# Norm sums as narrow products with tokens on partitions, and a condition row replicated by TensorE

## What was changed

For the norms in `SPREAD` (1, 2 and 7 to 11) the roles in the product are swapped. The squares of one chunk and one block of 128 tokens become the weights, and the moving operand is one column of ones. The sum of a token then stands on that token's partition, one column for each of the two blocks. Between two chunks TensorE runs a 256-column filler whose result nobody reads. Root and reciprocal work on [128, 2]; TensorE then spreads the two columns back to all partitions, by a product of the column broadcast to 128x128 with the identity, and VectorE's scaling reads the reciprocals from PSUM. Norm 2 uses two columns (ones and squared gains divided by 1024), its roots and reciprocals are [128, 4], and it spreads four. Fillers behind the sums are now one (four in norm 2), and two more behind the spread.

At the start one row of the condition is loaded into a cleared tile, TensorE replicates it with a matrix of ones (two products of 512 columns), and ScalarE's Silu reads PSUM; the ones are set by VectorE and no longer loaded. ScalarE does the Silu between the second and the third pair of squares. Filler products with 128 columns stand ahead of the replication (4), behind it (2) and behind norm 0's sums (22). Norms 0, 4, 5 and 6 keep their form.

```diff
-WARM = {1: 9, 2: 9, 7: 8, 8: 8, 9: 8, 10: 8}
+START_WARM = 4, 2, 22
+SPREAD = (1, 2, 7, 8, 9, 10, 11)
+WARM = 1, 2
...
@@ scalar engine
-            act.dma_start(ones, ins["consts"][:, 0:P]).then_inc(sem("ones_landed"), 16)
-            act.dma_start(cond_rows[:, 0, :], ins["cond_rows"][0]).then_inc(sem("cond_landed"), 16)
+            act.wait_ge(sem("cond_cleared"), 1)
+            act.dma_start(cond_rows[0:1, 0, :], ins["cond_rows"][0, 0:1, :]).then_inc(sem("cond_landed"), 16)
...
-                act.activation(rstd[:, 1, :], unit(u)[:, 0:T], ACT.Sqrt, scale=1.0 / D,
+                sums, root_ = (unit(u)[:, 0:2 * TB:2], roots[:, 0:TB]) if n in SPREAD else (unit(u)[:, 0:T], rstd[:, 1, :])
+                act.activation(root_, sums, ACT.Sqrt, scale=1.0 / D,
                                bias=vec("eps")[:, n > 1:(n > 1) + 1]).then_inc(sem("root_ready"), 1)
...
-            for some in PAIRS_OF:
+            for part, some in enumerate(PAIRS_OF):
+                if part == 2:
+                    act.wait_ge(sem("cond_spread"), 1)
+                    act.activation(cond_rows[:, 0, :], psum[:, 3, :], ACT.Silu).then_inc(sem("cond_ready"), 1)
...
-            act.activation(rstd[:, 1, :], rstd[:, 0, :], ACT.Sqrt).then_inc(sem("root_ready"), 1)
-            act.activation(small[:, T:2 * T], small[:, 0:T], ACT.Sqrt).then_inc(sem("root_ready"), 1)
+            act.activation(roots[:, 2 * TB:4 * TB], roots[:, 0:2 * TB], ACT.Sqrt).then_inc(sem("root_ready"), 2)
...
@@ tensor engine, norm
-                    mm = pe.matmul(unit(u)[:, 0:T], ones, squares[:, k, :], start=(k == 0), stop=(k == DC - 1))
-                    if n == 2:
-                        mm = pe.matmul(unit(u)[:, 512:512 + T], gains2(k // 4)[:, (k % 4) * P:(k % 4 + 1) * P],
-                                       squares[:, k, :], start=(k == 0), stop=(k == DC - 1))
+                    if n in SPREAD:
+                        of = gain_cols[:, k, :] if n == 2 else ones[:, 0:1]
+                        for b in range(TB):
+                            mm = pe.matmul(unit(u)[:, 2 * b:2 * b + (2 if n == 2 else 1)], squares[:, k, b * P:(b + 1) * P],
+                                           of, start=(k == 0 and b == 0), stop=(k == DC - 1), skip_group_check=True)
+                        if k < DC - 1:
+                            keep_warm(unit(u)[:, 512:512 + T], 1)
+                    else:
+                        mm = pe.matmul(unit(u)[:, 0:T], ones, squares[:, k, :], start=(k == 0), stop=(k == DC - 1))
                 mm.then_inc(psum_full, 1)
-                if n == 2:
-                    u = U["ffn0_a0"]
-                    open_unit(pe, u)
-                keep_warm(unit(u), WARM.get(n, 0))
+                if n in SPREAD:
+                    keep_warm(unit(u)[:, 512:512 + T], WARM[0] if n != 2 else 4)
+                    pe.wait_ge(sem("roots_inverted"), SPREAD.index(n) + 1)
+                    for root_ in range(2 if n == 2 else 1):
+                        for b in range(TB):
+                            at = (4 * TB if n == 2 else TB) + TB * root_ + b
+                            mm = pe.matmul(unit(u)[:, 512 + T * root_ + b * P:512 + T * root_ + (b + 1) * P],
+                                           roots[:, at:at + 1].broadcast_to([P, P]), ident,
+                                           start=(root_ == 0 and b == 0), stop=True, skip_group_check=True)
+                    mm.then_inc(sem("root_spread"), 1)
+                    if n < N_NORMS - 1:
+                        keep_warm(unit(u)[:, 0:T], WARM[1])
...
-            pe.wait_ge(sem("ones_landed"), 16)
+            def keep_warm_ones(n):
+                for _ in range(n):
+                    pe.matmul(psum[:, 2, 0:P], ones, ones, start=True, stop=True, skip_group_check=True)
+            pe.wait_ge(sem("ones_ready"), 1)
+            keep_warm_ones(START_WARM[0])
+            pe.wait_ge(sem("cond_landed"), 16)
+            for half in range(2):
+                mm = pe.matmul(psum[:, 3, 512 * half:512 * half + 512], ones,
+                               cond_rows[:, 0, 512 * half:512 * half + 512], start=True, stop=True)
+            mm.then_inc(sem("cond_spread"), 1)
+            keep_warm_ones(START_WARM[1])
             norm(0, hT)
+            keep_warm_ones(START_WARM[2])
...
@@ vector engine
+            dve.memset(cond_rows[:, 0, :], 0.0).then_inc(sem("cond_cleared"), 1)
+            dve.memset(ones, 1.0).then_inc(sem("ones_ready"), 1)
...
             def root(n):
+                if n in SPREAD:
+                    dve.wait_ge(sem("root_ready"), n + 1)
+                    dve.reciprocal(roots[:, TB:2 * TB], roots[:, 0:TB]).then_inc(sem("roots_inverted"), 1)
+                    dve.wait_ge(sem("root_spread"), SPREAD.index(n) + 1)
+                    return
...
-                        last = dve.scalar_tensor_tensor(dst[:, k, :], src[:, k, :], scale[:, k:k + 1], rstd[:, 0, :],
+                        last = dve.scalar_tensor_tensor(dst[:, k, :], src[:, k, :], scale[:, k:k + 1], root_of(n),
...
+                if n in SPREAD:
+                    dve.wait_ge(sem("h_whole"), H_PARTS * (n - 3) + H_PARTS)
+                    dve.sem_inc(psum_free[U[f"norm{n}"] % 4], 1)
...
             def squared_gains():
-                for k in range(DC):
-                    gain = vec("final1")[:, k:k + 1]
-                    last = dve.tensor_scalar(gains2(k // 4)[:, (k % 4) * P:(k % 4 + 1) * P], ones, gain, gain, ALU.mult,
-                                             ALU.mult)
-                link(last)
-                for half in range(2):
-                    last = dve.tensor_scalar(gains2(half), gains2(half), 1.0 / D, None, ALU.mult)
-                link(last)
+                link(dve.memset(gain_cols[:, :, 0:1], 1.0))
+                link(dve.tensor_tensor(gain_cols[:, :, 1], vec("final1"), vec("final1"), ALU.mult))
+                link(dve.tensor_scalar(gain_cols[:, :, 1], gain_cols[:, :, 1], 1.0 / D, None, ALU.mult))
...
@@ vector engine, norm 2
-            dve.wait_ge(sem("root_ready"), 3)
-            link(dve.reciprocal(rstd[:, 0, :], rstd[:, 1, :]))
+            dve.wait_ge(sem("root_ready"), 4)
+            dve.reciprocal(roots[:, 4 * TB:6 * TB], roots[:, 2 * TB:4 * TB]).then_inc(sem("roots_inverted"), 1)
+            dve.wait_ge(sem("root_spread"), SPREAD.index(2) + 1)
...
-            dve.wait_ge(sem("root_ready"), 4)
-            link(dve.reciprocal(small[:, 0:T], small[:, T:2 * T]))
             for k in range(DC):
-                last = dve.scalar_tensor_tensor(xT[:, k, :], xT[:, k, :], vec("final1")[:, k:k + 1], small[:, 0:T],
-                                                ALU.mult, ALU.mult)
+                last = dve.scalar_tensor_tensor(xT[:, k, :], xT[:, k, :], vec("final1")[:, k:k + 1],
+                                                unit(U["norm2"])[:, 512 + T:512 + 2 * T], ALU.mult, ALU.mult)
             link(last)
+            dve.sem_inc(psum_free[U["norm2"] % 4], 1)
```

More of the change, by code:

```diff
@@ L491, in build @@
         cond_rows = sb("cond_rows", [P, 3, D])
+        roots = sb("roots", [P, 16])
+        gain_cols = sb("gain_cols", [P, DC, 2])
         mod_junk = sb("mod_junk", [P, D], BF16)
@@ L560, in build @@
         gateT, b2_rows = area(ARENA - T, T), cond_rows[:, 0, :]
-        def gains2(half):
-            return rstd[:, :, :].rearrange("p a t -> p (a t)") if half == 0 else mod_junk[:, :].bitcast(F32)
         hm = area(4096, FC, T)
@@ L895, in _ @@
             act.wait_ge(sem("x_landed"), 16)
-            for some in PAIRS_OF:
+            for part, some in enumerate(PAIRS_OF):
+                if part == 2:
+                    act.wait_ge(sem("cond_spread"), 1)
+                    act.activation(cond_rows[:, 0, :], psum[:, 3, :], ACT.Silu).then_inc(sem("cond_ready"), 1)
                 some = slice(some[0], some[-1] + 1)
                 act.activation(hT[:, some, :], xT[:, some, :], ACT.Square).then_inc(sem("squares_ready"), 1)
-            act.wait_ge(sem("cond_landed"), 16)
-            act.activation(cond_rows[:, 0, :], cond_rows[:, 0, :], ACT.Silu).then_inc(sem("cond_ready"), 1)
             act.wait_ge(sem("vecs_landed"), 16)
@@ L1490, in keep_warm @@
                 for _ in range(n):
-                    pe.matmul(of[:, 512:512 + T], ones, consts[:, 0:T], start=True, stop=True, skip_group_check=True)
+                    pe.matmul(of, ones, consts[:, 0:T], start=True, stop=True, skip_group_check=True)
             def norm(n, squares, before_last=None):
@@ L1741, in _ @@
             open_unit(pe, u)
-            keep_warm(unit(u), WARM_ROUTER)
+            keep_warm(unit(u)[:, 512:512 + T], WARM_ROUTER)
             pe.wait_ge(sem("mask_ready"), 1)
@@ L2144, in early_lows, with root_of @@
                         sem("early_split"), 1)
+            def root_of(n):
+                return unit(U["norm2" if n == 3 else f"norm{n}"])[:, 512:512 + T] if n in SPREAD or n == 3 else rstd[:, 0, :]
             def root(n):
```

(16 more changed lines are left out.)

## The program it belongs to

```python
def rms_norm(x, g):
    xf = x.astype(jnp.float32)
    y = xf * lax.rsqrt(jnp.mean(xf * xf, axis=-1, keepdims=True) + EPS)
    return (y * g.astype(jnp.float32)).astype(x.dtype)

# first block
cs = jax.nn.silu(c)
mod = cs @ mod_w[l] + mod_b[l]
sh1, sc1, g1, sh2, sc2, g2 = [m[:, None, :] for m in jnp.split(mod, 6, axis=-1)]
h = rms_norm(x, norm1_g[l]) * (1.0 + sc1) + sh1
x = x + g1 * hybrid_mixer(h, ...)
h = rms_norm(x, norm2_g[l]) * (1.0 + sc2) + sh2
x = x + g2 * moe_ffn(h, ...)
x = rms_norm(x, final_g)

# second block: five FFN sublayers (one of them on the context), attention with pooling, a convolution mixer
hn = modulate(rms_norm_2(h, g), m[:, :, base], m[:, :, base + 1])
h = h + 0.5 * m[:, :, base + 2] * swiglu(hn, w13, w2)
...
return rms_norm_2(x, final_g)
```

## Baseline

| what | value |
|---|---|
| median of three runs | 2666.05 us |
| the profiled execution | 2664.03 us |
| its span in the trace | 2662.2 us |
| TensorE products busy | 2606.1 us (98%) |
| VectorE busy | 2151.6 us (81%) |
| ScalarE busy | 1627.6 us (61%) |
| DMA, mean over the span | 292 GB/s |
| granted TensorE clock, mean | 0.992 |

### Profiler output for the unedited kernel

How to read it: one execution, slowest core, us unless ns; L and a number is a source line. 1 busy time by engine, 2 the same in 40 slices (tenths; PEclk the granted TensorE clock), 3 DMA queues, 4 the chain that set the end, 5 groups by cost and what they waited for, 6 DMA issues and landing times. The chain is left out here.

```text
span 2662.2 us, 44087 instructions
## 1 busy us (share of the span) xinstructions
PE 2606.1 (98%) x17684; PEld 2392.0 (90%) x17684; DVE 2151.6 (81%) x2050; ACT 1627.6 (61%) x1455; POOL 0.4 (0%) x6
## 2 busy tenths in 40 slices
PE   7999999999999999999999999999999999999998
PEld 6898878888888888888887999999899999999998
DVE  6778789999999999999998888786566867756553
ACT  3355368888888888888885443444454444343542
POOL 0000000000000000000000000000000000000000
PEclk9999999999999999999999999999999999999999
DMA  9843679999999999999996877777337767755551
GB/s 387 307 154 112 255 308 384 396 398 391 400 397 394 397 396 396 395 394 392 398 390 211 296 265 279 285 278 255 127 111 271 295 216 287 291 185 180 170 181 63
DMA packets 160822, 777.70 MB, mean 292 GB/s; under 512 B 12304, under 2 KB 38032, under 8 KB 97456
## 3 DMA queue, kind: packets, MB, share of 16 engines
q1 hardware_dynamic: 156352, 768.68, 75.6%
q10 hardware_dynamic: 4336, 7.07, 0.9%
HBM read 774.66 MB, written 1.05 MB: 291 GB/s over the span
## 5 line engine op out<-in xcount | busy, mean ns | idle before, releaser
L2494 DVE TENSOR_TENSOR w_low<-ring,w_high 128x2048 fp32r<-128x2048 f32 x363 | 809.3, 2285 | 17.6 <-ACT w_high L1049 13.6
L1049 ACT ACTIVATE w_high<-ring 128x2048 fp32r<-128x2048 f32 x363 | 680.3, 1908 | 61.4 <-PE psum L1792 60.9
L1207 ACT ACTIVATE w_high<-ring 128x2048 fp32r<-128x2048 f32 (+1 forms) x207 | 377.1, 1832 | 490.2 <-PE psum L1418 405.9
L2721 DVE TENSOR_TENSOR w_low<-ring,w_high 128x2048 fp32r<-128x2048 f32 (+1 forms) x207 | 450.4, 2187 | 275.5 <-ACT w_high L1207 274.6
L1418 PE MATMUL psum<-h_high,w_low 128*128 128x256 f32 x2080 | 588.7, 283 | 0.0
L1418 PE MATMUL psum<-h_high,w_high 128*128 128x256 f32 x2080 | 582.1, 280 | 2.5 <-DVE w_low L2721 1.3
L1418 PE MATMUL psum<-h_low,w_high 128*128 128x256 f32 x2080 | 583.0, 282 | 0.0
L1418 PEld LDWEIGHTS psum<-h_high,w_high 128*128 128x128 f32 x2080 | 394.7, 190 | 6.1 <-issue 3.0
L1418 PEld LDWEIGHTS psum<-h_high,w_low 128*128 128x128 f32 x2080 | 391.2, 188 | 0.0
L1418 PEld LDWEIGHTS psum<-h_low,w_high 128*128 128x128 f32 x2080 | 390.3, 188 | 0.0
L1792 PE MATMUL psum<-w_high,xg 128*128 128x512 f32 x1056 | 295.7, 402 | 0.0
(11 more groups left out here) (341 smaller groups left out, 3795.0 us busy)
## 6 DMA issues: line engine op xcount, KB each, us to landing
ring<-in_exp_w SPq DMA_DIRECT2D x363, 1024.0 KB, 9.0
ring<-in_ffn_w SPq DMA_DIRECT2D x135, 1024.0 KB, 5.7
ring<-in_mod_w SPq DMA_DIRECT2D x96, 1024.0 KB, 5.7
hT<-in_exp_w SPq DMA_DIRECT2D x33, 1024.0 KB, 9.9
ring<-in_ffn_w SPq DMA_DIRECT2D x40, 768.0 KB, 4.7
ring<-in_w_in SPq DMA_DIRECT2D x24, 1024.0 KB, 7.8
ring<-in_even_w_in SPq DMA_DIRECT2D x12, 1024.0 KB, 6.9
ring<-in_conv_w_in SPq DMA_DIRECT2D x12, 1024.0 KB, 5.0
```

The lines of the kernel that those rows point to most:

```text
L1049: act.activation(high_ap(j, D), slot_ap(PLAN.moe_slot + j), ACT.Copy).then_inc(sem("expert_high_ready" + c.x), 1)
L1207: act.activation(high_ap(m, cols), slot_ap(s, 2, cols), ACT.Copy).then_inc(sem("w_high_ready"), 1)
L2494: dve.tensor_tensor(low_ap(PLAN.moe_slot + j, D), slot_ap(PLAN.moe_slot + j), high_ap(j, D).bitcast(F32), ALU.subtract).then_inc(sem("expe ...
L2721: dve.tensor_tensor(low_ap(s, cols), slot_ap(s, 2, cols), high_ap(m, cols).bitcast(F32), ALU.subtract).then_inc(sem("w_split"), 1)
```

## Forecast, written ahead of the run

TensorE's chain, broken almost only by the norms, was taken as the bound: +10.6 (norms 1, 7 to 11) - 2.1 (norm 2) - 4.1 (start) = +4.4 on 2664.03, 2668.4; with 2.0 to the median, 2670.5. Range 2660 to 2681.

## On the chip

The edit hardly moved the run time (+0.27%).

| | before | after |
|---|---|---|
| median (range, runs) | 2667.18 us (2663.41 to 2670.53, 20) | 2673.32 us (2669.61 to 2679.79, 20) |
| profiled execution | 2664.03 us | 2673.68 us |
| its span | 2662.2 us | 2671.9 us |

The ratio is 1.0027 with a 95% interval of 1.0021 to 1.0033: the change costs 0.27%, some 7 us. Forecast were 2670.5 and a range of 2660 to 2681.

What follows compares the result with a forecast made beforehand.

Steps and rivals of the forecast that it cites:

- The sign and the mechanism: Norms 1, 7 to 11: sums 3.07 us longer, tail 1.30 shorter, +10.6 over six; whole kernel slower by 4.4.
- rival of free narrow products: Sums: weight loading hides under long products, each norm gains 1.73 us, total 2646; chance 0.17.
- Norms 7 to 11: Five norms with tokens on partitions: each +1.77 us, sums 6.54 us instead of 3.47.
- the 7.5 to 8.0 named: Norms 7 to 10: scaling starts 7.5 to 8.0 us after the stage's last product, 6.06 before.
- Reading PSUM: VectorE's scaling after a norm: reading reciprocals from PSUM costs nothing, 478 ns against 0.50 us from SBUF.
- Norm 1: Norm ahead of the MoE part: same shape and price as norms 7 to 11, +1.77 us.
- the clock falls in the sums: Sums of six norms: 3.4 us at half pace cost 1.7 each, +10.2, total 2680.7; chance 0.12.
- the low clock at its start stays as it is: Norm 2, behind the MoE loops: its low clock at the start is unchanged; norm 2's total forecast is -2.1 us.
- The start: Up to z0's end: earlier condition row and full clock end z0 at 49.8 instead of 53.97, -4.1 us.
- The clock part: z0's beginning: 22 fillers behind norm 0 cut idle time from 7.3 to 2 us, giving the full clock level.
- the start gives nothing: Start: row lands at 9.5, slow clock lasts into norm 0; +4.1, total 2674.6; chance 0.13.

Runs made afterwards that it cites:

- e1: Changed kernel without the long filler products between chunks, in every norm of SPREAD; 2656.24 us, ratio to the kernel before 0.9961.
- e9: Changed kernel without long products, narrow products taking 128 equal columns (in norm 2 the column pair 64 times); 2646.93 us, ratio to before 0.9925.
- e3: Changed kernel with norms 1 and 2 back in the old form; 2668.81 us, ratio to the kernel before 1.0007.
- e2: Changed kernel with all norms in their old form, so the new start alone; 2657.14 us, ratio to the kernel before 0.9965.
- e12: The same kernel as e2 (new start, all norms old), timed a second time; 2659.13 us, ratio to the kernel before 0.9971.
- e8: Changed kernel plus four long products ahead of norm 1's sums, in TensorE's idle time; 2672.48 us, ratio to the kernel before 1.0022.
- e11: Changed kernel with 128 columns instead of one in each narrow product, long products kept; 2667.81 us, ratio to the kernel before 1.0007.
- e7: Changed kernel with two long products instead of one between chunks in norms 1 and 2; 2677.70 us, ratio to the kernel before 1.0037.
- e4: Changed kernel with norms 1 and 2 in the old form and no long products in norms 7 to 11; 2657.31 us, ratio to before 0.9966.
- e10: e9 with norms 1 and 2 in the old form; 2652.51 us, ratio to the kernel before 0.9943.

## Afterwards

### Why the prediction was right, and what in it was not

**The sign and the mechanism** held: the 16 narrow products take as long as the eight wide ones, the seven long ones come on top, and the small root and reciprocal don't pay for them. The rival of free narrow products is out: 0.216 us each with one column (e1), 0.224 with 128 (e9). The 25 ns floor that the Trainium skill ("TensorE: Matmul & The Clock Gate", "Back-to-back issue gap") gives for 1 to 64 columns isn't the price here: each of two passes took 0.108 us. That agrees with the same page's section "LDWEIGHTS (loading the stationary operand)", by whose rule a load of 128 weight columns is about 107 ns.

**Norms 7 to 11**: forecast +1.77 each, measured +1.89; the sums were 8 x 0.88 = 7.04 us with the filler behind them, where 6.54 + 0.43 = 6.97 stood in the prediction. The scaling came 7.95 after the first sum product, within the 7.5 to 8.0 named, with 1.00 across these norms. Reading PSUM cost VectorE nothing (0.49 us in the chain, 0.50 before). By the medians (e3 less e2) the five cost 11.7 rather than 9.45; with e12's ratio in place of e2's it is 9.6, so the difference is no more than such medians wander.

**Norm 1** is the step that failed: it was counted as one of six equal norms. In the trace it costs 8.18 instead of 1.77. The rival "the clock falls in the sums" was priced for all six and is true of this one and of norm 2 alone, where TensorE comes out of idleness (1.38 us at norm 1) into a stage of which half the time has one column in flight. It takes both, the idle time and the one-column products: e8 (no idle time) keeps the clock, and so do e3 (wide products behind the same idle time) and e9 and e11 (128 columns behind it). Each is one trace, but together they leave little to chance: in the three with one column behind an idle time (the changed kernel, e1, e7) norm 1 has 13.7, 3.4 and 10.2 us at 0.50, and in the ten with wide or 128-column products it has none. What norm 1 costs in a typical execution is less sure than that it costs more than the others: norms 1 and 2 together are some 5 us by the medians. That the Trainium skill (same page, "What's actually happening") has activity release the throttle agrees; that an engine busy without a gap can lack it is what e1 and e9 add.

**Norm 2**: "the low clock at its start stays as it is" failed in the same way. It was 3.4 us long (1435.1 to 1438.6) and became 13.65. Here too the form decides: the stretch is 10.2 to 17.1 us in the four traces with one column and 3.4 to 6.8 in the ten others. The norm takes 16.14 us instead of 12.07, and the stage behind it is 3.73 shorter, so +0.34 instead of -2.1. Not all of the 3.73 is the change of form: with the norm in its old form behind the new start the stage is already 1.4 to 2.3 shorter than before (e2, e3, e4, e10, e12), which no run explains; the rest, some 1.8, is the second reciprocal and the wait for a low part that are gone. That what the change saves in the norm itself is real shows in e9: 9.82 us.

**The start** was forecast at -4.1 and is -4.8 up to norm 1 in the trace, by other steps than I had named. The row was there at about 7.4, not 6.2, as the start of the replication shows. The replication took 3.78 us where 3.4 stood in the prediction, which had reckoned with half pace; the profile's first record of the clock is later than that, so that half pace is read from durations alone. Silu and reciprocal were at 11.30 and 16.24 instead of 9.7 and 15.25. z0's end, as z1's first product, is 50.5 instead of 49.8 and was 53.6, so z0 gives 3.1 of the 4.8; the prediction took 49.8 against 53.97, the modelled end of z0's last product, and so counted 0.35 too much. The other 1.7 lie between z0 and norm 1, and no run explains them. The clock part was right in the trace, but isn't sure to come (e3, e7, e9, e10). By the medians the start gives 8 to 9 us (e2, e12). The rival "the start gives nothing" is out.

**The sum by the medians**: start -8.8 (e2 and e12), norms 7 to 11 +11.7, norms 1 and 2 +5, together +8, against 0.0027 x 2667 = 7.2 measured. The forecast had -4.1, +8.85 and -0.3. So 4.7 too little gain stood against 2.9 and 5.3 too little loss; the total of 2670.5 came out 2.8 low because they nearly cancel, not because each was known: the price of a narrow product was understood, what the clock and the start would cost or give was not. Of this, the start's surplus stays open: no trace shows one place for it.

### What to carry to other kernels

Price a narrow fp32 product by its two loads of 128 weight columns, not by its moving columns: swapping the operands of a reduction shortens only what reads the result. If TensorE's clock is in danger in such a stage, widen the narrow products up to the time that they take anyway, instead of setting long ones between them: that gave 5.03 us a norm instead of 7.95. And ask of each stage that is made emptier what TensorE did just ahead of it; the same stage took 7.95 us at norm 8 and 14.31 at norm 1. Don't price a clock effect from one trace: norms 1 and 2 cost 10.7 us in a pair of traces (12.5 less the 1.8 that came back) and some 5 in the medians.

### What the runs showed of the hardware

- An fp32 product of 128x128 weights took 0.216 us with 1 moving column (e1) and 0.224 with 128 (e9), 0.434 with 256 (before).
- TensorE can be busy without a gap and still be granted 1.2 GHz: 13.6 us with 13.60 busy at 0.50 in each of norms 1 and 2 of the changed kernel. With 128 columns in place of one in the same products (e11) it was 1.00 at norm 1.
- A stage with one column in half of its time stayed at 2.4 GHz where TensorE entered it without a gap (norms 7 to 11). Behind 1.38 us of idleness (norm 1) and 3.1 us (norm 2) it was entered at 2.4 GHz as well, fell to 1.2 within 1.1 us and stayed there for 13.65 us.
- 22 filler products in an idle time of 7.3 us at the start were worth 2 us at once and 4 to 8 in the medians; in four of eleven traces with the new start z0 had 3.4 us at 1.2 GHz near its beginning in spite of them.
- VectorE's scaling of 128x256 took 476 ns with the reciprocals in PSUM (after) and 479 with them in SBUF (before).
